# Transposes of a hybrid attention and recurrence layer moved from TensorE to DMA

### What does this kernel compute?

```python
def hybrid_layer(x, c, w_ada, ...):            # x (16, 2048, 1024) float32
    shift, scale, gate = jnp.split(jax.nn.silu(c) @ w_ada + b_ada, 3, axis=-1)
    h = rms_norm(x, norm_g) * (1.0 + scale[:, None, :]) + shift[:, None, :]
    z = h @ w_in                               # 1024 -> 3072
    xl, gl, q, k, v, ga = jnp.split(z, cuts, axis=-1)       # 512 each
    xl = causal_depthwise_conv(xl, conv_w, conv_b)
    y_lru = rg_lru(xl, ...) * jax.nn.silu(gl)
    q, k = per-head rms_norm(q), rms_norm(k)   # 8 heads of 64
    # each query: the 3 past blocks of 256 keys with the largest q . mean(k), and its own block
    y_att = moba_attention(q, k, v) * jax.nn.silu(ga)
    y = jnp.concatenate([y_lru, y_att], axis=-1) @ w_out    # 1024 -> 1024
    return x + gate[:, None, :] * y
```

### Which lines change?

The steps `tr` and `yt` go. SyncE now issues DMA transposes from SBUF to SBUF: of each normalised 128-token tile (128x1024) into HT, and of each head pair's attention result (128x256) into YA. VectorE applies scale and shift to HT in place (step `mo`). HT and YA have two buffers; HN has two tiles in place of four. SyncE has a list of steps of its own. The third part of w_ada goes into the space for keys and values, its load waiting for the first use of that space by w_ada, and w_out is loaded without a wait. All lists of steps are new.

```diff
-    HT = sb("HT", [128, 8, 512], BF16)
+    HT = sb("HT", [128, 2, 8, 512], BF16)
-    HN = sb("HN", [128, 4, 1024], BF16)
+    HN = sb("HN", [128, 2, 1024], BF16)
-    YA = sb("YA", [128, 4, 256], BF16)
+    YA = sb("YA", [128, 2, 4, 256], BF16)
-    WADG = WO
+    WADG = [KV[:, (4096 if kt < 4 else 8256) + kt * 1024:(4096 if kt < 4 else 8256) + kt * 1024 + 1024] for kt in range(8)]
...
     def pe(e):
-            elif k == "tr":
-                pair, half = i // 2, i % 2
-                w.wait_ge(d_con, "cb")
-                w.wait_ge(d_hn, (n, pair * 2 + 1))
-                for kk in range(4):
-                    for u in range(2):
-                        o = e.transpose(w16(st)[:, kk * 256 + u * 128:kk * 256 + u * 128 + 128],
-                                        HN[:, pair * 2 + u, (half * 4 + kk) * 128:(half * 4 + kk + 1) * 128], IDENT)
-                o.then_inc(p_w.sem, p_w.tick(wnum[st]))
             elif k in ("zq", "zk", "zx", "zl"):
                 ft = {"zx": 0, "zl": 4, "zq": 8, "zk": 12}[k] + i
-                w.wait_ge(d_w, wn("tr", n, 3))
+                w.wait_ge(d_ht, (n, 1))
...
-            elif k == "yt":
-                B = i
-                w.wait_ge(d_y, B * 4 + 3)
-                for hp in range(4):
-                    for qt in range(2):
-                        o = e.transpose(w16(st)[:, hp * 256 + qt * 128:hp * 256 + (qt + 1) * 128], Y[:, hp, qt, :], IDENT)
-                o.then_inc(p_w.sem, p_w.tick(wnum[st]))
             elif k == "ou":
                 B, qt, nh = n, i // 2, i % 2
                 w.wait_ge(ld_wo, 0)
-                w.wait_ge(a_w, wn("yt", 0, B))
                 for c in range(4):
+                    w.wait_ge(ld_y[c], B)
                     w.wait_ge(d_lru, ("yl", B // 2, c))
...
     def act(e):
             if k == "xl":
-                w.wait_ge(p_w, wn("tr", n - 1, i // 2 * 2 + 1))
+                w.wait_ge(ld_h[(i + 2) % 4], h_before(n, i))
...
-            elif k == "yt":
-                w.wait_ge(p_w, m)
-                w.wait_ge(p_w, wn("ou", i - 1, 3))
-                e.activation(YA[:].rearrange("p h n -> p (h n)"), w16(st)[:, :], AF.Copy).then_inc(a_w.sem, a_w.tick(m))
...
     def dve(e):
-            elif k == "tr":
-                pair, half, s = i // 2, i % 2, n // 4
+            elif k == "mo":
                 w.wait_ge(d_par, "mod")
-                for z in ("zq", "zk", "zx", "zl"):
-                    w.wait_ge(p_w, wn(z, n - 1, 3))
-                for z in ("zv", "zg"):
-                    w.wait_ge(p_w, wn(z, n - 1, pair * 2 + 1))
-                w.wait_ge(p_w, m)
-                for kk in range(4):
-                    kt = half * 4 + kk
-                    o = e.tensor_scalar(HT[:, kt, pair * 256:(pair + 1) * 256], w16(st)[:, kk * 256:(kk + 1) * 256],
-                                        AMOD[:, kt, s:s + 1], ADAF[:, kt, s:s + 1], ALU.mult, ALU.add)
-                o.then_inc(d_w.sem, d_w.tick(m))
+                for u in (i * 2, i * 2 + 1):
+                    w.wait_ge(ld_h[u], (n, u))
+                for kt in range(8):
+                    h = HT[:, n % 2, kt, i * 256:(i + 1) * 256]
+                    o = e.tensor_scalar(h, h, AMOD[:, kt, n // 4:n // 4 + 1], ADAF[:, kt, n // 4:n // 4 + 1], ALU.mult, ALU.add)
+                o.then_inc(d_ht.sem, d_ht.tick((n, i)))
...
     def pool(e):
-        for kt in range(8):
-            e.dma_start(out=WADG[:, kt, :], in_=wada_d[kt * 128:(kt + 1) * 128, 2048:3072]) \
-                .then_inc(ld_adg.sem, ld_adg.tick(kt))
...
+            elif k == "wg":
+                w.wait_ge(p_w, wn("ada", 0, 0))
+                for half in range(2):
+                    c0 = 12352 if half else 4096
+                    e.dma_start(out=KV[:, c0:c0 + 4096].rearrange("p (k n) -> p k n", k=4),
+                                in_=wada_d[half * 512:(half + 1) * 512, 2048:3072].rearrange("(k p) n -> p k n", p=128)) \
+                        .then_inc(ld_adg.sem, ld_adg.tick(half))
             elif k == "wo":
-                w.wait_ge(p_w, wn("gate", 0, 3))
                 e.dma_start(out=WO[:], in_=wout_d.rearrange("(k p) n -> p k n", p=128)).then_inc(ld_wo.sem, ld_wo.tick(0))
...
     def sp(e):
-        for st in dve_plan:
+        for st in sp_plan:
...
+            elif k == "ht":
                 w.wait_ge(d_hn, (n, i))
+                for z in ("zq", "zk", "zx", "zl"):
+                    w.wait_ge(p_w, wn(z, n - 2, 3))
+                for z in ("zv", "zg"):
+                    w.wait_ge(p_w, wn(z, n - 2, i))
+                e.dma_start_transpose(out=HT[:, n % 2, :, i * 128:(i + 1) * 128], in_=HN[:, i % 2, :]) \
+                    .then_inc(ld_h[i].sem, ld_h[i].tick((n, i)))
+            elif k == "yd":
+                B, hp = i // 4, i % 4
+                w.wait_ge(d_y, i)
+                w.wait_ge(p_w, wn("ou", B - 2, 3))
+                e.dma_start_transpose(out=YA[:, B % 2, hp, :].rearrange("p (a q) -> p a q", a=2),
+                                      in_=Y[:, hp, :, :].rearrange("p a q -> p (a q)")).then_inc(ld_y[hp].sem, ld_y[hp].tick(B))
```

More of the change, by code:

```diff
@@ L85 @@
[L85 to L89, removed]
@@ L107 @@
-POOL_ORDER = (
-    "aaaabcbacbcbcbcbcaaedbcddabcddabcbcedbcdbcabcdbcadbcadbcdbcbcbdcabcdbcbdcbcabcddaaddbcdabcbcbdcdbcbbccdbcadddaad"
-    "ddabcdbcdbcadbcbcbacdbdcbdcaaddbbccdbbccdabcddbcabcdadbcddbcabcdbbccbcdabbdccbcadadddbcbcdbcbdcbbcdcbcbcdddddddd"
-    "dd")
+    "accbbgbgghbhbgcgbhcghhbnhgnoddeeihoinjkddjffbkfgoeqqhcnnieonfocjnnbkbgobiqgojnnkohbqgchegeibcgojnnhkoihfhbonnogp"
+    "oojdhpnnkffopbpdgennbhofogpinneohpoonnjpkdodbcnnoigbjknnoogbpehbgcgbhoobhnncognnghcobiognnohbonnjgonhofhondhnnoo"
@@ new lines @@
+    "eloknnoidoeopmpnnkeoonnjpoonnpfonnfodfoonndbbognnocogoihnnbleoojnnikcongpoomhnnbbjoonnpgnnhoppookbgnnoenoohbgnno"
+    "connogihonnohbnnoogcojhnnhokilonnofonnpopnnoojpkmonnopoeonnfoonndoonndoonnppnnofofoonniennookponionnlonjoondonno"
+    "ponnodnoonkmjononnoeonnoboonnfognnofoohnnfonndonfobeonnogionnobonnobjonnikeoeojnnokpoonnghpnnoobhpoggnnboionnopo"
+    "ngkohnnobojcgoccihdhnbhcnngdjodcobhopnngpkbnegopohebohnnpgbibgcgcjnnhookihfbonnjobhcoogdknnphfonngppoehfiopdjekf"
+    "obnnpgodnnodnichoopnnjokbobgonnpgbhponngbhobcnnooenngogihonobhnnobogegnnoohkiobjcghonnjdhochoelnneokfoppmffnndon"
@@ new lines @@
+    "nodoonnidonnpoocojnnkfioponnleoonnboonnpbgobonngcmohnnojkbonnhobgoonnpgoonngphophnnoieoonnboonnhckonngojbonnogbo"
+    "nnohdgonnoihfhoonnlcoknnjopopmoennedonnoponionnopkonnojlnoonononnodnnoofonnmoionnoponnjopoknnopononnoononndopnoo"
+    "nnoonnonofonnonoononnoonnofonnonoonnoononnoponnoponnononoonnopooppppp")
+ACT_ORDER = (
+    "aaaaaacbcbbaabbcbcbmdadmeeggmhiddhjffbifajekmcmegfmchmbibmbgjhijbkcmeaegmbchigmmfbmmjhdamijffkbdmmebmfgmemhmamid"
+    "djbcmgmbhijbkebmcmbbmmcmamcbgmmbmhmmfmadmmeimgmjdealmmiemmhjmmkffmmdafdmmbbmmcgmmbehmmigcmajlmbmbhmmjmkmibmmmeab"
+    "mmcmmgmmbmmchmmimmgamfmjmhmimmljmmefmmdmmadmmkmmffmmgemmimgmmammhmmdjmmdmmlmimmhemmjbmmfmmafmmfmkdfmbmmmemmgmmbb"
+    "hjgimmeemmhimmjmmbkmmbmgmmimmbhacjccgdmbamcdmhdjcabkmibmmeebmabmgbcchimgmfbmhmbjcadimmjfkamemfgdhjefibmmmdmdgmcm"
+    "himbbjmmbkbmmbcmmemgmmabmbmemimgbhcmhdmcjemmeaifjklffmmdmmmmdgamdmchmmifjgmmmmmebmbbmmlcmmhibmmbmmjmmkmmemmgbmmc"
+    "immhbmmbmmdmmgfjmmcimmhjlkmmemdemmgmmimmmmhmmmjdmmfmmgmmlmhmjmmimmmmkmmmmmmmmdmmmmmmmmffmmmmmmmmmmmmmmmm")
@@ new lines @@
+DVE_ORDER = (
+    "bcbcbicbcadbbdccefiefegfbbegfefccgefggfgekdhbkrglrilmkckhjjehjfdbrtcgtnopirljimnoepfereltfmgremtifgnnfopolebfpgc"
+    "grgljefrsgkshbhcjjmmsesfnkrogeipfjdnslrgossdkribpkemflcehhmfhesgnnfefrgegefofpgibrecgflergfogjipgkbrcqklrssbchhh"
+    "mmsdsiirdjnjkjbokpcefernofhgpleqrflsbghmehecsgiifrssnoefmghnbferfpgcgliefroggpqbljrssscdmrsjhkbkcssirnomjpjlinop"
+    "rslqskbrckmdrefjgjbjdcrknmejopnfiolpeerlimsmgfshhgesffrnopelsfghnmierfbopciggklgebdfckrkhrgebsfrscefrisgnogemfbs"
+    "perfelnifogpgcrljergehfrmbkcgsmjfssngopjlsnkdrihoijefspmdkkrblgsirecfemfsgesfrgehnonpefrfolggepbferfghhelfgrckgg"
+    "qijibssrmmnjchopjkdnklrbhkscophdjrsqlesrfeeifgmergfhhesffgssrgnopelmgrfnofeegpifkrgigjlqsshhrmmnonkpslsrmioqrkjp"
+    "lsrssnromsnkrjjroppsrsrssssss")
@@ L113, in rows @@
+POOL_ORDER = (
+    "aaaaeffaabcbcabacbbccbcdbcdadbcadddbcbcbbcdcabcdbcdabcdbecdadbcbcbbccdbbcacdbcbcdadadadbcbcdbcadbcdbbaccbcdbcdad"
+    "adddadbcdabdcbcdbcbcdbcabcdabddcabdcbcdbcdbcabcddbcabcddbcdabcdbcbcdbcdbacbcdbcbcdadaddbcbcdbcbcdbcdbcbcdbcddddd"
+    "dddd")
+SP_ORDER = (
+    "bbbaabbaabbabcafcccabbbacccecdebedeaabcccaddbaceebcdccebacdcbaecfcadedecbadbccdabccecdaedeebcbcacbcccdeacabadeca"
+    "debcbcfcdecabaccdbdceedbccadceeccacdcebcabbcdeddcceecdcccecdecdcedeccccdeccdedd")
 def rows():
@@ L125, in rows @@
     qk = [("qk", H, g) for H in range(64) for g in range(G0[H], G0[H + 1])]
-    yt = [("yt", 0, B) for B in range(16)]
     ou = [("ou", B, x) for B in range(16) for x in range(4)]
-    pe = [ada, row("tr"), zqk, row("zv"), row("zg"), row("zx"), row("zl"), ss, bc, row("cv"), row("gr"), row("gi"), sel,
```

(129 more changed lines are left out.)

28 lines of the change are left out of this document (4 added, 24 removed).

### Where does the old version spend its time?

One profiled execution on the slowest core, in us unless ns is written; L12 is line 12 of the kernel. 1 busy time (PEld: TensorE's weight loads), 2 busy tenths in 40 slices (PEclk: granted clock), 3 DMA queues, 4 the chain that ended last, 5 costly groups with the idle time before them and its releaser, 6 DMA issues.

```text
span 829.6 us, 20607 instructions; the slowest of 8 cores (825.7 to 829.6 us)
## 1 busy us (share of the span) xinstructions
PE 758.0 (91%) x7056; PEld 404.2 (49%) x7056; DVE 545.1 (66%) x1204; ACT 595.5 (72%) x781; POOL 275.8 (33%) x261
## 2 busy tenths in 40 slices
PE   0277899999999999999999999999999999999895
PEld 0233344545555555555555554545555555555452
DVE  0226587688877867667466788777778767546343
ACT  2113658766878787889899756778778797989970
POOL 9008124523650245211123445503651145111000
PEclk9999999999999999999999999999999999999997
DMA  8999914541203112231101313231203011120212
GB/s 176 174 200 176 132 52 86 119 153 53 78 27 128 27 50 80 75 106 53 53 26 45 110 31 114 87 128 53 77 27 103 27 53 53 30 74 27 78 41 113
DMA packets 24486, 68.33 MB, mean 82 GB/s; under 512 B 2241, under 2 KB 8513, under 8 KB 24386
## 3 DMA queue, kind: packets, MB, share of 16 engines
q1 hardware_dynamic: 14402, 51.55, 18.4%
q0 software_dynamic: 9984, 15.47, 12.8%
HBM read 65.70 MB, written 16.78 MB: 99 GB/s over the span
## 4 chain that ended last, share of the span: by engine, by line
PE 81%; DMA 6%; ACT 4%; DVE 3%; issue 3%; POOL 2%; another core or an unknown queue 0%; DVEq 0%; ACTq 0%; SPq 0%; POOLq 0%
PE W L367 24%; PE W L507 13%; PE W L392 11%; PE OB L487 9%; PE S L460 8%; DMA WI<-w_in 5%; PE S L466 4%; PE W L411 3%; ACT PT L595 2%; PE W L403 2%; PE W L359 2%; PE W L416 2%; PE W L422 1%; PE W L398 1%; PE W L496 1%
## 5 line engine op out<-in xcount | busy, mean ns | idle before, releaser
L367 PE MATMUL W<-HT,WI 128*128 128x512 bf16 x1024 | 240.6, 381 | 8.3 <-DMA WI<-w_in 6.3
L595 ACT ACTIVATE PT<-S 128x1024 bf16<-128x1024 f32 x224 | 222.5, 1023 | 29.1 <-PE S L466 19.1
L868 POOL TENSOR_TENSOR PT<-PT,CB 128x512 bf16<-128x512 bf16 x64 | 80.7, 1262 | 305.3 <-ACT PT L591 305.3
L856 POOL TENSOR_TENSOR RSC<-SM 128x8 bf16<-128x8 f32 x64 | 114.6, 1792 | 117.1 <-DVE SM L661 116.9
L367 PEld LDWEIGHTS W<-HT,WI 128*128 128x128 bf16 x1024 | 94.7, 98 | 114.3 <-issue 16.2
L487 PEld LDWEIGHTS OB<-KV,PT 128*128 128x128 bf16 x2176 | 90.4, 97 | 54.4 <-issue 31.4
L487 PE MATMUL OB<-KV,PT 128*128 128x65 bf16 x2176 | 108.5, 193 | 6.3 <-ACT PT L595 2.7
L392 PE MATMUL W<-WI,HT 128*128 128x512 bf16 x480 | 113.0, 379 | 0.2 <-ACT KV L536 0.2
L460 PE MATMUL S<-QR,KV 64*128 64x256 bf16 (+1 forms) x1152 | 101.0, 266 | 3.3 <-ACT PT L595 3.3
L656 DVE COPY TMP<-W 128x512 f32<-128x512 f32 x64 | 44.0, 689 | 43.1 <-ACT SQ L530 37.3
L507 PE MATMUL W<-WO,YL 128*128 128x512 bf16 x256 | 67.4, 387 | 1.5 <-ACT YA L582 1.3
(11 more groups left out here) (113 smaller groups left out, 1059.9 us busy)
## 6 DMA issues: line engine op xcount, KB each, us to landing
X<-x SPq DMA_DIRECT2D x63, 512.0 KB, 3.9
out<-X SPq DMA_DIRECT2D x32, 512.0 KB, 2.7
WI<-w_in POOLq DMA_DIRECT2D x5, 1024.0 KB, 58.0
KV<-w_ada POOLq DMA_DIRECT2D x8, 512.0 KB, 24.4
WO<-w_ada POOLq DMA_DIRECT2D x8, 256.0 KB, 78.7
WO<-w_out POOLq DMA_DIRECT2D x1, 2048.0 KB, 17.7
WI<-w_in POOLq DMA_DIRECT2D x8, 128.0 KB, 34.3
PT<-x SPq DMA_DIRECT2D x1, 512.0 KB, 23.3
```

The lines of the kernel that those rows point to most:

```text
L367: o = e.matmul(wb(st)[:, :], WI[:, kt, ft * 128:(ft + 1) * 128], HT[:, kt, :], start=(kt == 0), stop=(kt == 7))
L595: e.activation(PT[:, g % 2, :], S[g % 2][:, :], AF.Exp).then_inc(a_ex.sem, a_ex.tick(g))
L856: e.tensor_tensor(RSC[:, c:c + 8], sm(S_SSQS + c, S_SSQS + c + 8), bcast(sm(S_NHALF), [[0, 8]]), ALU.pow).then_inc(g_rsc.sem, g_rsc.tick(( ...
L868: e.tensor_tensor(p, p, bcast(TRI, [[0, 2], [0, 2], [1, 128]]), ALU.mult).then_inc(g_tri.sem, g_tri.tick(H))
```

### What were the times without the change?

| | |
|---|---|
| median of 3 runs | 831.27 us (831.18 to 832.2) |
| profiled execution, its time and span | 831.22 us, 829.6 us |
| PE busy | 758.0 us (91%) |
| ACT busy | 595.5 us (72%) |
| DVE busy | 545.1 us (66%) |
| POOL busy | 275.8 us (33%) |
| chain that ended last | PE 81%, DMA 6%, ACT 4%, DVE 3%, issue 3% |
| transposes copied out of PSUM | DVE to HT 42.8 us, ACT to YA 16.4 us |

### What happened to the run time?

The kernel now needs 4.0% more time.

The changed kernel takes 864.93 us (median of 4 runs) against 831.22 us: 1.0398 times the time before, 95% interval 1.0367 to 1.0428. It is slower, by 33.7 us between the medians and 33 us by the ratio.

A forecast was written before the change was run, and what follows sets the result against it. The prediction took TensorE to bound the kernel wherever the change acts after the start. From 831.3 us it took 27.9 for transposes and 2 for shorter waits, added 2 at the end and 3 at the start: 806 us, between 795 and 824.

The forecast's parts named there:

- the start, put at 3 us: At the kernel's start, with DMA engines full until about 100 us, the first two groups wait 3 us longer for HT.
- the strongest case on the other side: At the start, HT ready 15 us behind w_in, again in group two: about 836 us; chance of slower 0.17.
- The gain: All 384 transposes leave TensorE, 20.7 us for token groups and 9.8 us for attention outputs; 27.9 us on the path.
- Fewer waits later: VectorE and ScalarE lose PSUM reads and three PSUM buffers serve fewer steps: shorter waits, 2 us gained.
- The end: At the kernel's end the last transfer replaces transposes and a ScalarE copy of 1.03 us: 2 us lost.

### Why the forecast of a faster kernel was wrong

**The main cause.** The change loses its time in the first 140 us. TensorE is idle 91.7 us there in place of 48.6, 43.1 us more, and that exceeds the whole loss of 32.1 us in the span. The transposes of the first two token groups (512 tokens each), and the loads of x that share SyncE's list with them, run beside the weight loads; there a transpose took 5.0 to 29.7 us to land (median 15.4), later 3.1 to 8.3 (median 4.8). Two waits follow. The first products that need all of group 0's HT begin 20.0 us later (at 74.83 us, before at 54.84). Then ScalarE, which works in a fixed order, stands before a late tile of x and before an HN tile that a transpose still holds; TensorE, whose next step reads what ScalarE has yet to write, stops for 23.1 us though HT is there. That the loss lies in the start is shown by two runs. The whole start of the kernel before, put back ahead of the new long run, took 1.0060 of the time before, where the change took 1.0398, so 28 of 33 us came back; and with an eighth of the weight bytes loaded the change cost 5 us.

The Trainium skill, "DMA: Bandwidth & Descriptors", section "Issuing engines are not separate DMA queues", says that transfers of ScalarE, SyncE and GpSimd run on the same 16 DMA engines and interleave. The trace agrees: the weights are issued by GpSimd, and it is SyncE's transposes that took three times as long beside them.

**The step that failed: the start, put at 3 us.** The prediction saw that the DMA engines are full until about 100 us, and that a load in that crowd took 23.3 us, and still took 3 us as the likeliest cost of the start; it was 43.1 us of TensorE's time. It named the late HT as the strongest case on the other side and priced it at 15 us for each of two groups, 836 us in all, still 29 us under what was measured. The first wait was 20.0 us. The second was 23.1 us and came another way: TensorE did not wait for HT of group 1; ScalarE waited for x and for the HN tile that a transpose of that group was still reading. With group 0 put back on TensorE and four HN tiles, ScalarE still stood 12.7 and 11.0 us before tiles of x, and only 14 us came back. And with four HN tiles but all transposes by DMA, SyncE stood 34 us over the issue of the first four, so that the next loads of x went out at 52 us. So the transposes' landing, their issue ahead of the loads of x, and the order of the lists each have a part in these traces. How the loss divides among them was not settled: steps moved by hand made new stops of up to 11.6 us.

**The gain was sized too high.** The prediction took the busy time of TensorE's transposes, 30.5 us, and 27.9 us of it as on the path. The records of eight transposes last 0.61 us, but after 140 us the next product mostly starts 0.44 to 0.58 us after the first of them, most often 0.45. At 0.47 us for eight, an estimate from these starts, 384 transposes are worth 384 x 59 ns = 22.6 us: the record of such a group reaches past the start of the next one. TensorE's busy time fell by 18.4 us. The 4 us between may have gone to products at the lower clock, which no run separates: the granted clock was 0.69, a mix of the two levels, from 60 to 120 us, where TensorE stood still for 12.6 and 23.1 us, and 1.00 in the same stretch of the kernel before; the first products for v took 522 ns in place of 458.

**Fewer waits later, put at 2 us gained: the sign was wrong.** After 140 us TensorE is idle 30.3 us in place of 23.0. The waits for exponentials before scores grew from 3.3 to 6.6 us, and 4.7 us are waits for the transposed attention outputs, which before were waits of 1.7 us ahead of TensorE's transposes and of 1.3 us for their copy. The rows (us in total, times, longest), the kernel before first:

```profile
PE S L460 <- ACT PT L595: 3.3, 8, 0.6
```

```profile
PE S L458 <- ACT PT L584: 6.6, 14, 0.9
PE W L498 <- DMA YA<-Y: 4.7, 2, 2.4
```

**The end, put at 2 us lost, cost 0.7 us**, 2.5 in place of 1.9 us from the last transpose to the products; it is part of the 7.3 us more after 140 us.

With these in place of the prediction's terms the sum is 829.6 + 43.1 + 7.3 - 18.4 = 861.6 us, the span but for rounding. As parts of one profile they add up by construction; the runs above, not the sum, say where the loss comes from.

**What stays open.** TensorE would win by the change if its start cost nothing: 18.4 us less work against 7.3 us more idle time after 140 us. No run shows it. The run with the old start ahead of the new long run had some 14 us of stops where the lists meet and came out 0.4 to 0.8% slower than the kernel before. Whether new lists that are made for the slow transfers of the start reach the gain wasn't tried.

### What carries over to other kernels?

Work taken from a bound engine and given to transfers is free only where the transfers have room: read the DMA row by stretch, and price a new transfer by the landing times in the same stretch, not by those of the long run. In a kernel of fixed lists ask not only who needs the new transfer's result, but who needs the buffer that it reads: an in-order engine that waits for that buffer stops everything behind it. The record of a group of short matmuls can reach past the start of the next group (0.61 us here, where the next began after 0.45); take the distance between starts when you count what its removal is worth.

### What did the runs show of the hardware?

By the time of its packets a transpose by DMA is dearer here than a plain transfer of as many bytes. These are the rows of the queue that carries SyncE's transfers (packets, MB, packet time as a share of 16 engines) with an eighth of the weights, before and after:

```profile
q1 hardware_dynamic: 14402, 51.55, 18.8%
```

```profile
q1 hardware_dynamic: 66626, 64.15, 29.4%
```

51.55 MB took 18.8% of 807.4 us, 152 us of all 16 engines, or 340 GB/s. With the transposes it is 29.4% of 811.0 us, 238 us, so the 12.60 MB more took 87 us, or 146 GB/s, in 52,224 packets of 241 bytes on average. The Trainium skill, "Advanced Engine Details and Errata", section "X-Bar Transpose (TRN2)", has transposes as fast as regular transfers, at 350 to 400 GB/s. This case's rows disagree, and the measurement decides. The issue on SyncE also grew in the crowd: this row of the tile HT gives the issuing instruction's time in ns, least, median and most.

```profile
L889 SPq DMA_TRANSPOSE HT<-HN x32: 1215/1481/10727, 17.4 to 681.2; - x32
```

While one such instruction took up to 10.7 us, and 19.0 us in the run with four HN tiles, SyncE issued nothing else, the loads of x among it. After 140 us those of the changed kernel take 1.2 to 2.8 us.
